# Three places for gate and up weights up to expert 17, then two, in a 32-expert mixture layer

## The diff under test

The gate and up weights of experts 0 to 17 go to places 0, 1, 2 in turn, those of experts 18 to 31 to places 0 and 1 in turn. The third place takes its last part in space behind the router's small tables (`late0`) instead of in `g_ffn_bc`, which also holds two of the four result buffers. In the weight queue the down weights of expert e-2 follow the gate and up weights of expert e; before, those of e-1 did. The down weights of expert 29 come behind the gate and up weights of expert 31. All experts are written out on every engine. The transposes of p stay behind experts 1 to 3, the products of p move from experts 4 to 8 to experts 18 to 22, the counting of rows to expert 23 and the tables of the overflow to experts 24 to 26.

```diff
--- before.py
+++ after.py
@@ -68,12 +68,14 @@
 SCALE = HD ** -0.5
 ROOT_GUESS = 0x5F3759DF
 
-LEAD = 3 * RING + 1
-FIRST_LOOP = LEAD // RING
+LEAD = NE - RING + 1
 P_MOVES = ((0, 4), (1, 2), (3,))
-EMBED_FROM = 1 + len(P_MOVES)
-COUNT_AT = 9
+THIRD_LAST = 17
+EMBED_FROM = THIRD_LAST + 1
+COUNT_AT = EMBED_FROM + TILES
 THIRD = 2
+PLACE = [e % 3 if e <= THIRD_LAST else (e - THIRD_LAST - 1) % 2 for e in range(NE)]
+assert PLACE[THIRD_LAST] == THIRD and PLACE[NE - 1] == 1
 
 PAIRS_C = HC // 2
 STEPS = PAIRS_C * QT
@@ -221,9 +223,6 @@
         g_ffn_bc = at(place(D), D)
         ck_diag = [g_ffn_bc[:, n * SEQ:(n + 1) * SEQ] for n in range(2)] + [at(b_tail + (6 + n) * SEQ, SEQ) for n in range(2)]
         h_rows = [at(c4 + s % 2 * D, D)[s // 2 * SLOTS:(s // 2 + 1) * SLOTS, :] for s in range(RING)]
-        third_gate = at(region_c, DC, BANK)
-        third_up = [at(region_c + 4 * D, 2, BANK), at(xn0, 4, BANK), g_ffn_bc.rearrange("p (k n) -> p k n", k=2)]
-        third_up_k = [slice(0, 2), slice(2, 6), slice(6, 8)]
         y_rows = [at(c4 + 5 * D + s * BANK, BANK) for s in range(2)] + [g_ffn_bc[:, s * BANK:(s + 1) * BANK] for s in range(2)]
         ident = at(place(P), P)
         tri = at(place(SEQ), SEQ)
@@ -302,6 +301,9 @@
         no_row, row_f = small(NE), small(NE)
         assert small_top[0] <= small0 + P + 2 * PAGE * HC + 4 * TILES * HC
         late0 = small0 + P + 2 * PAGE * HC + 4 * TILES * HC
+        third_gate = at(region_c, DC, BANK)
+        third_up = [at(region_c + 4 * D, 2, BANK), at(xn0, 4, BANK), at(late0, 2, BANK)]
+        third_up_k = [slice(0, 2), slice(2, 6), slice(6, 8)]
         h2n = [at(region_c + 2 * D, D), at(region_c + 3 * D, D), at(late0, D), at(late0 + D, D)]
         p0 = small0 + 7016 - 2 * D - TILES * DP
         p_nat = at(p0, TILES, DP)
@@ -605,43 +607,35 @@
 
             sp.wait_ge(wo_full, 2 * QT)
             load_expert(1, 1)
+            def load_third(e, parts):
+                gate_rows, up_rows = (w[e:e + 1].rearrange("o (p k) f -> p (o k) f", k=DC) for w in (wg, wu))
+                if 0 in parts:
+                    sp.dma_start(third_gate, gate_rows).then_inc(third_in, 16)
+                for n in parts:
+                    sp.dma_start(third_up[n], up_rows[:, third_up_k[n], :]).then_inc(third_in, 16)
+
             sp.wait_ge(h2_stored[0], 32)
-            third = wu[THIRD:THIRD + 1].rearrange("o (p k) f -> p (o k) f", k=DC)
-            sp.dma_start(third_gate, wg[THIRD:THIRD + 1].rearrange("o (p k) f -> p (o k) f", k=DC)).then_inc(third_in, 16)
-            for dst, ks in zip(third_up[:2], third_up_k):
-                sp.dma_start(dst, third[:, ks, :]).then_inc(third_in, 16)
+            load_third(THIRD, (0, 1))
             sp.wait_ge(hgT_full, 1)
             load_down(1, 1)
-            sp.dma_start(third_up[2], third[:, third_up_k[2], :]).then_inc(third_in, 16)
-
-            sp.wait_ge(gu_full, 1)
-            load_expert(4, 0)
-            sp.wait_ge(gu_full, 2)
-            load_expert(3, 1)
-            for e in (2, 3):
-                sp.wait_ge(y_full, e - 1)
-                load_down(e, e % 2)
-            sp.wait_ge(gu_full, 4)
-            load_expert(5, 1)
-            sp.wait_ge(y_full, 3)
-            load_down(4, 0)
-            sp.wait_ge(gu_full, 5)
-            load_expert(6, 0)
-            sp.wait_ge(y_full, 4)
-            load_down(5, 1)
-            with sp.Fori(4, NE // 2) as i:
-                for s in range(2):
-                    sp.wait_ge(gu_full, i * 2 + (s - 2))
-                    load_expert(i * 2 + (s - 1), 1 - s)
-                    sp.wait_ge(y_full, i * 2 + (s - 3))
-                    load_down(i * 2 + (s - 2), s)
+            load_third(THIRD, (2,))
+            for e in range(3, NE - 1):
+                before = max(n for n in range(e) if PLACE[n] == PLACE[e])
+                sp.wait_ge(gu_full, before + 1)
+                if PLACE[e] == THIRD:
+                    load_third(e, (0, 1, 2))
+                else:
+                    load_expert(e, PLACE[e])
+                if e >= 4:
+                    sp.wait_ge(y_full, e - 3)
+                    load_down(e - 2, e % 2)
             sp.wait_ge(gu_full, NE - 2)
             for n in range(LAST_PARTS):
                 ks = slice(n * DC // LAST_PARTS, (n + 1) * DC // LAST_PARTS)
                 for m, w in enumerate((wg, wu)):
                     rows = w[NE - 1:NE].rearrange("o (p k) f -> p (o k) f", k=DC)
                     sp.dma_start(w_gu[1][m][:, ks, :], rows[:, ks, :]).then_inc(gu_last[n], 16)
-            for e in (NE - 2, NE - 1):
+            for e in (NE - 3, NE - 2, NE - 1):
                 sp.wait_ge(y_full, e - 1)
                 load_down(e, e % 2)
 
@@ -843,14 +837,8 @@
             for c in range(RING):
                 gather(0, c)
             pool.wait_ge(lists_ready, 2)
-            for c in range(FIRST_LOOP * RING):
-                move_rows(0, c)
-            base = step.n
-            with pool.Fori(FIRST_LOOP, NE // RING - 1) as i:
-                step.off = (i - FIRST_LOOP) * (2 * RING)
-                for c in range(RING):
-                    move_rows(i, c)
-            step.n, step.off = base + 2 * RING * (NE // RING - 1 - FIRST_LOOP), 0
+            for e in range(NE - RING):
+                move_rows(0, e)
             for e in range(NE - RING, NE + 2):
                 move_rows(0, e, last=True)
             for s in range(RING):
@@ -1177,13 +1165,10 @@
                 expert(0, e)
                 if e == COUNT_AT + 2:
                     route_exps()
-                if 1 <= e < EMBED_FROM:
+                if 1 <= e < 1 + len(P_MOVES):
                     copy_pT_tiles(e - 1)
                 if EMBED_FROM <= e < EMBED_FROM + TILES:
                     copy_p_emb(e - EMBED_FROM)
-            with act.Fori(FIRST_LOOP, NE // RING - 1) as i:
-                for q in range(RING):
-                    expert(i, 1 + q)
             for e in range(NE - RING + 1, NE):
                 expert(0, e, last=e == NE - 1)
             copy_y(0, NE - 1)
@@ -1703,13 +1688,13 @@
                 n = [n for n, ks in enumerate(third_up_k) if ks.start <= k < ks.stop][0]
                 return third_up[n][:, k - third_up_k[n].start, :]
 
-            def gate_up(s, signal, parts=None, third=False):
+            def gate_up(s, signal, parts=None, place=None):
 
                 for k in range(DC):
                     if parts is not None and k % (DC // LAST_PARTS) == 0:
                         pe.wait_ge(parts[k * LAST_PARTS // DC], 32)
                     for m in range(2):
-                        last = mm(bank(s)[m * SLOTS:(m + 1) * SLOTS, :], hgT[s][:, k, :], third_weights(m, k) if third else w_gu[s][m][:, k, :],
+                        last = mm(bank(s)[m * SLOTS:(m + 1) * SLOTS, :], hgT[s][:, k, :], third_weights(m, k) if place == THIRD else w_gu[s if place is None else place][m][:, k, :],
                                   start=(k == 0), stop=(k == DC - 1))
                 last.then_inc(signal, 1)
 
@@ -1743,10 +1728,6 @@
                 pe.wait_ge(dn_in[c % 2], loads(i, c, 2))
                 down(c % 2, y_full)
 
-            def weights_in(i, c):
-                skipped = c % 2 == 0 and (not isinstance(i, int) or num(i, c) > THIRD)
-                return loads(i, c, 2) - (16 if skipped else 0)
-
             def expert(i, c, last=False):
 
                 first = isinstance(i, int) and num(i, c) == 0
@@ -1756,13 +1737,13 @@
                 if last:
                     gate_up(c % 2, gu_full, gu_last)
                 else:
-                    third = isinstance(i, int) and c == THIRD
-                    if third:
-                        pe.wait_ge(third_in, 64)
+                    uses = PLACE[:c + 1].count(PLACE[c])
+                    if PLACE[c] == THIRD:
+                        pe.wait_ge(third_in, 64 * uses)
                     else:
                         for m in range(2):
-                            pe.wait_ge(gu_in[c % 2][m], weights_in(i, c))
-                    gate_up(c % 2, gu_full, third=third)
+                            pe.wait_ge(gu_in[PLACE[c]][m], 16 * uses)
+                    gate_up(c % 2, gu_full, place=PLACE[c])
                 if first:
                     rows_step(i, c + 1)
                 if exists(i, c - 1):
@@ -1779,13 +1760,10 @@
                     count_rows()
                 if e == COUNT_AT + 2:
                     list_over()
-                if 1 <= e < EMBED_FROM:
+                if 1 <= e < 1 + len(P_MOVES):
                     transpose_p_tiles(e - 1)
                 if EMBED_FROM <= e < EMBED_FROM + TILES:
                     embed(e - EMBED_FROM)
-            with pe.Fori(FIRST_LOOP, NE // RING - 1) as i:
-                for q in range(RING):
-                    expert(i, 1 + q)
             for e in range(NE - RING + 1, NE):
                 expert(0, e, last=e == NE - 1)
             down_step(0, NE - 1)
@@ -2445,9 +2423,6 @@
```

(3 more changed lines are left out.)

## The program it belongs to

```python
def hier_moe(h, w_grp, b_grp, w_rt, b_rt, w_gate, w_up, w_down):
    ...                                     # gates: two experts of one group for each row
    y = jnp.zeros_like(h)
    for g in range(N_GROUPS):               # 4 groups of 8 experts
        a = jnp.einsum('nld,edf->nlef', h, w_gate[g])        # d = 1024, f = 512
        b = jnp.einsum('nld,edf->nlef', h, w_up[g])
        act = jax.nn.silu(a) * b * gates[:, :, g, :, None]
        y = y + jnp.einsum('nlef,efd->nld', act, w_down[g])
    return y

    x = x + hier_moe(rmsnorm(x, lw['g_ffn']), ...)
    gate = jax.nn.sigmoid(rmsnorm(x, lw['g_ple']) @ lw['w_ple_gate'])
    x = x + (p_i.astype(x.dtype) @ lw['w_ple']) * gate       # p_i: 520 x 256
```

## Baseline

| | us |
|---|---|
| median of 3 runs | 1015.48 (1012.97 to 1017.1) |
| the profiled execution's own time | 1014.26 |
| its span in the profile | 1012.5 |
| TensorE matmuls, busy | 867.2 |
| gate and up matmuls (L1712), busy | 262.6 |
| idle of TensorE ahead of them, ended by `in_w_up` | 54.5 |
| down matmuls (L1727), busy | 117.5 |

### Its profile

How to read it: one execution, slowest core, us unless ns; L and a number is a source line. 1 busy time by engine, 2 the same in 40 slices (tenths; PEclk the granted TensorE clock), 3 DMA queues, 4 the chain that set the end, 5 groups by cost and what they waited for, 6 DMA issues and landing times.

```text
span 1012.5 us, 11482 instructions
## 1 busy us (share of the span) xinstructions
PE 867.2 (86%) x4281; PEld 453.6 (45%) x4281; DVE 348.2 (34%) x710; ACT 196.1 (19%) x395; POOL 261.1 (26%) x342
## 2 busy tenths in 40 slices
PE   5999877988999997599999897779788787984994
PEld 3888655654563545244433343333333333331442
DVE  5799967427435567100000301000000000002652
ACT  3110234333232121111111121111010101101431
POOL 6989865312310000211111101011111101001110
PEclk9999978898999997699999999879888979997998
DMA  9899955369986225888999999999999999996111
GB/s 310 320 340 378 336 207 203 115 232 401 348 318 271 85 104 224 294 346 349 413 396 410 398 390 417 392 411 406 413 410 403 410 395 428 417 412 273 43 42 41
DMA packets 54124, 316.50 MB, mean 313 GB/s; under 512 B 11278, under 2 KB 24142, under 8 KB 33336
## 3 DMA queue, kind: packets, MB, share of 16 engines
q1 hardware_dynamic: 35024, 233.28, 58.1%
q0 software_dynamic: 14480, 76.17, 19.9%
q10 hardware_dynamic: 4576, 6.46, 1.8%
HBM read 309.31 MB, written 14.82 MB: 320 GB/s over the span
## 4 chain that ended last, share of the span: by engine, by line
PE 57%; DMA 29%; DVE 5%; issue 2%; POOL 2%; ACT 2%; SPq 1%; POOLq 0%; DVEq 0%; ACTq 0%
DMA arena<-in_w_up 22%; PE psum L1712 16%; PE psum L1309 9%; PE psum L1391 6%; PE psum L1840 5%; PE psum L1532 5%; PE psum L1727 4%; DMA arena<-in_cache_v,indices 3%; DMA arena<-in_w_down 2%; PE psum L1674 2%; PE psum L1455 1%; PE psum L1697 1%; PE psum L1555 1%; PE psum L1434 1%; PE psum L1403 1%
## 5 line engine op out<-in xcount | busy, mean ns | idle before, releaser
L1712 PE MATMUL psum<-arena 128*64 128x512 f32 x1024 | 262.6, 672 | 55.1 <-DMA arena<-in_w_up 54.5
L1712 PEld LDWEIGHTS psum<-arena 128*64 128x64 f32 x1024 | 87.5, 154 | 205.8 <-issue 197.7
L2436 DVE TENSOR_TENSOR arena<-arena,psum 64x512 f32<-64x512 f32 x32 | 22.1, 691 | 368.1 <-ACT arena L1160 368.1
L1727 PE MATMUL psum<-arena 128*64 128x512 f32 x512 | 117.5, 600 | 3.8 <-DMA arena<-in_w_down 3.3
L1309 PE MATMUL psum<-arena 128*128 128x260 f32 x384 | 86.5, 388 | 0.0
L1391 PE MATMUL psum<-arena 128*128 128x260 f32 x320 | 80.0, 404 | 2.5 <-DVEq L2004 2.5
L753 POOL TENSOR_TENSOR arena<-arena 128x2048 f32<-128x2048 f32 x18 | 81.5, 4538 | 0.2
L822 POOL COPY indices<-row_list 128x1 int32 (+1 forms) x26 | 4.6, 178 | 291.1 <-ACT arena L1166 291.1
L1309 PEld LDWEIGHTS psum<-arena 128*128 128x128 f32 x384 | 73.9, 193 | 12.3 <-issue 0.8
L1160 ACT ACTIVATE arena<-psum 64x512 f32<-64x512 f32 x32 | 18.9, 589 | 288.5 <-PE psum L1712 288.5
L1727 PEld LDWEIGHTS psum<-arena 128*64 128x64 f32 x512 | 40.8, 138 | 74.3 <-issue 73.6
(11 more groups left out here) (331 smaller groups left out, 876.4 us busy)
## 6 DMA issues: line engine op xcount, KB each, us to landing
arena<-in_w_down SPq DMA_DIRECT2D x32, 2048.0 KB, 24.4
arena<-in_w_gate SPq DMA_DIRECT2D x31, 2048.0 KB, 17.6
arena<-in_w_up SPq DMA_DIRECT2D x30, 2048.0 KB, 22.0
arena<-in_w_in SPq DMA_DIRECT2D x11, 1024.0 KB, 7.6
arena<-in_x_prompt SPq DMA_DIRECT2D x8, 512.0 KB, 6.5
arena<-in_w_ple_gate SPq DMA_DIRECT2D x1, 4096.0 KB, 25.9
arena<-moe_rows SPq DMA_DIRECT2D x4, 1024.0 KB, 8.0
arena<-in_w_up SPq DMA_DIRECT2D x6, 512.0 KB, 16.6
```

Source lines behind the costliest of these rows:

```text
L1712: last = mm(bank(s)[m * SLOTS:(m + 1) * SLOTS, :], hgT[s][:, k, :], third_weights(m, k) if third else w_gu[s][m][:, k, :], start=(k == 0), ...
L1727: last = mm(bank(6 + s)[n * SLOTS:(n + 1) * SLOTS, :], actT[s][:, k, :], w_dn[s][:, k, n * BANK:(n + 1) * BANK], start=(k == 0), stop=(k = ...
```

## Timing with the edit

Run time went up by 2.4%.

The changed kernel took 1039.89 us (median of 6 runs, 1036.69 to 1043.64), the kernel before 1015.25 us (6 runs). The ratio is 1.0242, 95% interval 1.0214 to 1.027: 24.6 us slower.

What follows compares the result with a forecast made beforehand. From expert 11 on the weight transfers were taken to set the pace, 16.33 us per expert. Third place -3.2, two places +3, late down 29 +4.9 us sum to +4.7 us: about 1020.2 us, range 1011 to 1026 us.

Steps and rivals of the forecast that it cites:

- The sign of the sum: Whole kernel: -3.2 + 3 + 4.9 = +4.7 us, slightly slower than the kernel before.
- the term for two places: Behind expert 17: load for e+2 waits one TensorE cycle, 15.73 of 16.33 us; restart takes 2 to 3 us; 3 us lost.
- Down 29 behind gate and up of 31: At the end: down 29 lands at 903.1 us, last down products end at 923.6 instead of 918.7 us, 4.9 us later.
- The third place's gain: Transfers between 435 and 480 us: pause near 466 us goes, the one near 439 us stays; worth 3.2 us.
- The p products: Moving them takes 3.70 us per expert off a stretch where TensorE was late, not the transfers; brings nothing there.

## Review

### Why the prediction was wrong

The forecast was 1020.2 us, slightly slower, with a chance of 0.43 for slower by over 0.5% and of 0.45 for within 0.5%; 1039.89 us was measured, 2.4% slower than the kernel before. The sign of the sum and the mechanism, down weights that come late where two places are left, were right; one term was far too small.

**The main cause.** The change puts the down weights of expert e-2 in the queue behind the gate and up weights of expert e. While three places are in turn, that does no harm (403 GB/s at 600 to 700 us, 405 before). With two places, gate and up of e wait until TensorE is through with gate and up of e-2, and the down weights, whose own place has long been free, wait with them: those of expert 19 went out at 727.51 us, and at 713.06 us where they stood ahead. TensorE then stands waiting for those down weights, and behind them has to do gate and up of e before the next load can go. With down weights put ahead again at experts 20 to 30 and at the end (below: the order undone), and nothing else touched, the kernel took 1012.93 us, 0.9976 of the kernel before; at experts 20 to 30 alone, 1018.21 us. The late order alone, put into the kernel before from expert 7 on, made it 1043.7 us, 1.0306 of its time. So the order is enough to cause the loss, and undoing it takes the loss away.

**The step that failed** is the term for two places, "for five experts I count 3 us lost". It measures 21.3 us (ratio 1.0242 down to 1.0032 with down weights put ahead again at experts 20 to 30; the intervals leave about 17 to 26 us). The forecast saw that a load waits for one TensorE cycle, set that cycle (15.73 us) against the transfer time of one expert (16.33 us), and let a restart of 2 to 3 us exceed the 0.6 us between them. Three things in this were too small:
- The load. I took 16.33 us, the pace of a running queue, and 2 to 3 us for the restart. Down weights landed about 20 us after the gate weights ahead of them were issued (726.66 to 746.8 us, 764.51 to 784.5 us). The transfers had stopped and moved 246, 213 and 328 GB/s in the first three microseconds; and before the down weights had landed, gate weights of the next expert, issued at 780.23 us, shared the transfers (the weight queue moved 7.32 MB from 764.5 to 784.6 us, where one expert has 6.29 MB).
- The cycle. I took 15.73 us from rows in which TensorE had not waited. Behind a wait the down products took 5.35 us instead of 3.60 us, so the cycle was 17.6 us (746.8 to 764.47 us); the profile before already showed 5.35 us for down products behind a wait of 3.26 us, at 908.58 us. Together a pair of experts took 37.7 us, not the 34 to 35 us that the forecast's numbers give (15.73 + 16.33 and the restart), where a running queue takes 32.7 us: 2.5 us lost for each expert instead of the 0.6 us counted (3 us over five).
- The count. I let only the five experts with a p product pay. The pairs without one took 35.0, 33.0 and 36.7 us (down products that start at 823.07, 858.05, 891.02 and 927.70 us), still over 32.7 us. With the p products cut to an eighth of their columns the kernel still took 1037.2 us. Over the ten experts from 708.98 to 891.02 us the profile has 182.0 us, against ten times 16.33 us, 163.3 us: 18.7 us, near the 21.3 us of the runs. The last pair, 4.0 us over, ends with the wait for down 29, which belongs to the next term.

**Down 29 behind gate and up of 31** was forecast at 4.9 us. It measured 5.7 us (1.0032 against 0.9976, with down weights put ahead again at experts 20 to 30; the intervals leave 1 to 10 us) and 4.9 us by the ratios with down 29 alone put ahead again (1.0242 to 1.0194, a wide interval). The profiles agree: with the end as in the change the last down products end at 923.4 us (forecast 923.6), with down 29 put ahead as well at 918.5 us. That the end time fits so closely is in part luck, since two small misses cancel: down 29 began at 901.24 us, not 903.1, and the cycle behind it took 13.8 us, not 12.0, with down products of 6.29 us behind the wait.

**The third place's gain** was forecast at 3.2 us, from a pause of the transfers near 466 us in the profile before, for want of a place. The pause is gone in the profile of the changed kernel (413 GB/s at 465 to 480 us, 344 before), and from 435 to 480 us it moved 16.77 MB instead of 15.28 MB, which at 415 GB/s is 3.6 us of transfers. With the order undone the kernel is 0.24% under the kernel before, 2.4 us, but the interval (0.9946 to 1.0007) allows no gain at all as well. From 695 to 905 us TensorE waits 20.1 us for weights in that kernel (14.3 us for up, 5.8 us for down) and for none from 700 to 800 us, while before it waited 32.5 us for up weights. But the last down products end at 918.5 us, before at 918.7 us. A shorter wait of TensorE does not shorten a stretch that the transfers fill, as forecast; and from 480 to 860 us they moved 402.8 GB/s on average (153.08 MB), before 406.0 GB/s (154.27 MB), with the transfer engines as busy, which by an estimate takes back about 3 us.

**The p products** were forecast to bring nothing where they left; no run shows that by itself, but the kernel with the order undone, in which they have moved too, is not faster beyond its interval. Where they went, cutting them to an eighth brought 2.7 us by the medians (3.5 us by the ratios), which the runs do not separate from nothing.

**The range**, up to 1026 us, was too narrow on the slow side: a closed loop of TensorE and the transfers was sized almost as if each ran at its best pace. Here the wait of either made its own next step longer: the down products behind a wait took 5.35 us instead of 3.60 us, and the transfers took three microseconds from a stop to their full rate.

### What to carry to other kernels

In a queue that issues in order, an entry that has to wait holds back every entry behind it: ask of each entry when its own place is free, and put first the one that is free first, above all if the consumer needs it first. When a load waits for a consumer that waits for that load's neighbour, add up one whole turn of the loop with the durations seen behind a wait (a restarted transfer, products behind an idle stretch) and compare it with the transfer time of what one turn serves. An order that is harmless with a spare place must be checked again where the spare place ends.

### What the runs showed of the hardware

Products behind a long wait of TensorE took longer here. In the changed kernel 16 down products took 5.35 us behind 4.46 us without work (at 746.82 us), and 3.65 us behind 0.52 us (at 945.28 us). The granted clock over the former, at 746.8 to 752.1 us, was 0.68 of full speed, a mean between the two levels of 1.2 and 2.4 GHz, and 1.00 over the gate and up products at 757.4 to 764.4 us. These two stages of the changed kernel:

```profile
746.80:752.10 5.30, 5.28 (x16) 1.76 (x16) 0.00 (x0) 0.00 (x0) 0.00 (x0) 0.68 1.00 430
757.40:764.40 7.00, 7.00 (x35) 2.43 (x36) 0.00 (x0) 0.68 (x2) 1.15 (x2) 1.00 0.32 125
```

One core, running alone, moved 403 to 406 GB/s on average over 380 us (480 to 860 us, with the order undone and in the kernel before). The Trainium skill, page "DMA: Bandwidth & Descriptors", section "Where 436 GB/s comes from", gives 435 GB/s as the ceiling of the fabric, and about 358 GB/s, one core's half of a memory stack, as what binds transfers from HBM. The averages stay under the first and lie above the second; here the measurement decides.

Why the transfers ran at 402.8 instead of 406.0 GB/s with the third place in turn (in the kernel with down weights put ahead again) was not tried. The page of that kernel has 36464 packets in the weight queue for the same 233.28 MB, before 35024; up weights of the third place come in three pieces, six times instead of once. It also has 34 instruction packets instead of 28.
